# A hybrid attention and SSD layer in float32: attention values move into a later ride

## Chip, cores, metric

One core of one Trainium2 chip. The metric is the device time of one execution in microseconds (us), median of several runs. Engines are called PE (TensorE, matmuls), ACT (ScalarE), DVE (VectorE), POOL (GpSimd) and SP (SyncE).

## What is computed

A decoder layer over 512 tokens of 1024 features. The part that the change touches is the sliding-window attention: 16 query heads, 4 key/value heads, head size 64, blocks of 128 tokens that see themselves and the block before. Cut from the reference:

```python
def banded_sink_attention(q, k, v, sinks):
    ...
    kb, vb = band(k), band(v)
    scores = jnp.einsum('bnqhgd,bnshd->bnhgqs', qb, kb).astype(jnp.float32) * (HEAD_DIM ** -0.5)
    ...
    m = jnp.maximum(scores.max(axis=-1), sink)
    p = jnp.where(valid, jnp.exp(scores - m[..., None]), 0.0)
    denom = p.sum(axis=-1) + jnp.exp(sink - m)
    probs = (p / denom[..., None]).astype(v.dtype)
    out = jnp.einsum('bnhgqs,bnshd->bnqhgd', probs, vb)

def reference(...):
    xn = rmsnorm(h, norm1_w[layer])
    proj = xn @ w_in[layer]
    q, k, v, z, xbc, dt_raw, ga_raw, gs_raw = _split(proj, IN_SPLITS)
    attn = banded_sink_attention(q, k, v, attn_sinks[layer]) @ w_attn_o[layer]
    xbc = jax.nn.silu(causal_dwconv(xbc, ssd_conv_w[layer], ssd_conv_b[layer]))
    ...
```

Around it stand the Mamba-2 mixer (`ssd_chunked`), the gates, a gated MLP with a short convolution, and norms.

## The kernel before

**Chunks and units.** All large matrix products are one list, `CHUNKS`. A chunk is 256 output features over all 512 tokens (in most kinds); it is worked in two *units* of 24 matmuls of 128 x 512. Each product is made in three matmuls, of the high and low parts of operands that are split in two (`three`, L1177 to L1179). For this ACT rounds each chunk's weights to `w_hi` (`split`, L576) and DVE subtracts to get `w_lo` (`split`, L830), one chunk ahead of PE. The weights stand in two slots of 8 KB per partition, so SP loads a chunk when the one two before it is split. Units are numbered here as the table of slots numbers them: unit = 2 x chunk + half. Units 14 to 21 are the kind `bc`, 22 to 25 `xs`, 26 to 29 `z`, 30 to 33 `xs`, 34 to 37 `z`.

**What follows a unit.** A unit goes to PSUM bank 0 or 1 by its half. For `bc` and `xs` ACT writes bias and one tap (L747), DVE adds three taps (L1125, the *taps*), ACT takes tanh (L751), DVE multiplies (L1130). PE may take the bank for the unit two later once the taps are done (`c_tap`). For `z` it is ACT's tanh (L758) and one multiplication on DVE into `sz` (L1137), which frees the bank.

**Rides.** Attention and the Mamba part have small matmuls. They ride along inside the units: `RIDES` holds, for each engine, which stage of which step is put into which slot. PE has two slots per unit (slot 0 after half of the unit's matmuls, slot 1 at its end), ACT and DVE have three (0 ahead of the unit's follow-up, 1 inside it, 2 behind it), POOL one. Every engine works its own list in that order, and waits at each instruction for the semaphores it names; what stands behind a waiting instruction on the same engine waits too.

**Attention steps.** There are 16 steps n, one for a group of four heads and a block of tokens. Steps 2p and 2p+1 are a *pair*, two groups of the same block. The stages of a step, with their lines:

- PE `scores` (L1223), for both steps of a pair at once, in the ride of the even step.
- ACT `own_scores` (L604); DVE `mask_and_max` (L905 to L913); ACT `exponentials` (L610, L613); DVE `probabilities` (L918 to L922, out `probs`).
- PE `probs_t`, transposes (L1232); ACT copies them to `probs_t` (L619).
- DVE `probs_t_own` (L928, out `probs_t_cur`) and POOL `probs_t_prev` (L538) mask that copy for the own and the previous block. Each has two buffers, by n modulo 2. From n = 2 on both wait for `a_pv` (shown as `att_pv`) to reach n // 2: the values of the pair before must have read the buffer.
- PE `values` (L1243), for both steps of a pair at once, in the ride of the odd step, into bank 7. It counts `a_pv` up.
- ACT `attended_hi` (L626, out `a_hi`), DVE `attended_lo` (L937, out `a_lo`), from bank 7.

Scores are made only for even n and values only for odd n; for the other n the ride is empty. Three units carry one pair.

Of the kernel before, what the change touches and what calls it, by code (L numbers as in the profile page):

```python
# [18 lines left out]
ACT = mybir.ActivationFunctionType  # L19
# [62 lines left out]
_n = 0  # L82
# [14 lines left out]
N_ATT = NT * HKV  # L97
# [16 lines left out]
def ride(engine, slot, what, n):  # L114
    RIDES.setdefault((engine, slot), []).append((n, what))
# [8 lines left out]


for _n in range(N_ATT):
    for _e, _w, _v in ATT_STAGES:
        ride(_e, int((2 * AT[("bc", 0)] - 4.5 + 1.5 * _n) * SLOTS[_e]) + _v, _w, _n)
for _n in range(N_SSD):
    for _e, _w, _v in SSD_STAGES:  # L130
        ride(_e, int(first_unit(_n) * SLOTS[_e]) + _v, _w, _n)
for _g in range(NG):
    _n = _g * NT + NT - 1
# [1319 lines left out]
```

## Time and profile before

| | us |
|---|---|
| median of 3 runs | 1051.74 (1051.51 to 1052.51) |
| the profiled execution | 1054.41 |
| its span | 1052.7 |
| PE busy in it | 1025.8 |

The profile is of one execution. Its page gives busy times and the chain of work that ended last; further views list an engine's waits, its instructions in order of time, and busy times by stretches. In the timelines a row gives the start, the length, the instruction and, in brackets, how long the engine stood idle ahead of it and what ended that. Lengths of back-to-back instructions overlap a little, so distances are best taken from start to start.

### The profile page before, as it was taken

The page shows a single profiled execution, that of the slowest core. Times are in us where ns is not written, and L with a number is a line of the kernel's source. Part 1 is how long each engine was busy: PE and PEld are TensorE (multiplying, and loading weights), DVE is VectorE, ACT ScalarE, POOL GpSimd, SP SyncE. Part 2 cuts the span into 40 slices and gives each one's busy share as a digit, 9 for nine tenths or more (in the row PEclk, how much of TensorE's full clock was granted, in tenths as well). Part 3 has the DMA queues.
Part 4 walks back from the last instruction along what each step waited for, and adds up shares of the span by engine and source line. Part 5 has one row for each costly group of instructions (what it writes and reads, how often), then busy time and mean ns, then how long its engine had stood idle before and what let it go on. Part 6 is the DMA issues. An engine that isn't in the chain of part 4 may idle for free.

```text
span 1052.7 us, 13318 instructions
## 1 busy us (share of the span) xinstructions
PE 1025.8 (97%) x4983; PEld 834.4 (79%) x4983; DVE 674.9 (64%) x918; ACT 450.8 (43%) x843; POOL 135.9 (13%) x134
## 2 busy tenths in 40 slices
PE   6999999999999899999999999999999999999997
PEld 6877777777787787878788888898888888888886
DVE  4537998785687786898774444557766666651323
ACT  6235656453445444546452221344444444431132
POOL 3001110111443310224420110000000000000000
PEclk9999999999999999999999999999999999999999
DMA  7622112225556233454435644133233223233222
GB/s 224 124 89 80 63 60 79 81 81 129 146 131 156 85 116 101 130 134 143 124 113 169 230 130 150 40 102 99 86 113 115 84 80 101 81 139 99 86 74 80
DMA packets 123641, 117.01 MB, mean 111 GB/s; under 512 B 21357, under 2 KB 111797, under 8 KB 123589
## 3 DMA queue, kind: packets, MB, share of 16 engines
q1 hardware_dynamic: 95653, 95.26, 28.9%
q10 hardware_dynamic: 25344, 12.59, 4.9%
q0 software_dynamic: 2592, 8.46, 2.2%
q8 instruction: 34, 0.56, 0.2%
q14 instruction: 18, 0.15, 0.1%
HBM read 109.93 MB, written 6.36 MB: 110 GB/s over the span
## 4 chain that ended last, share of the span: by engine, by line
PE 75%; DVE 14%; issue 6%; ACT 2%; POOL 1%; DMA 1%; ACTq 0%; DVEq 0%; SPq 0%; POOLq 0%
PE banks L1177 24%; PE banks L1178 23%; PE banks L1179 23%; DVE conv_acc L1125 3%; DVE w_lo L830 3%; PE banks L1223 1%; PE banks L1275 1%; PE banks L1243 1%; ACT probs L610 1%; POOL xs L553 1%; PE banks L1190 1%; DMA x_nat<-in_x 1%; DVE small L908 1%; DVE scores L905 1%; DVE decay L961 1%
## 5 line engine op out<-in xcount | busy, mean ns | idle before, releaser
L830 DVE TENSOR_TENSOR w_lo<-w_raw,w_hi 128x1024 fp32r<-128x1024 f32 (+1 forms) x166 | 200.1, 1245 | 110.2 <-ACT w_hi L576 108.9
L576 ACT ACTIVATE w_hi<-w_raw 128x1024 fp32r<-128x1024 f32 (+1 forms) x170 | 166.7, 1029 | 115.5 <-PE banks L1179 107.6
L1177 PE MATMUL banks<-xn_hi,w_hi 128*128 128x512 f32 x528 | 215.0, 407 | 0.7 <-DVE w_lo L830 0.5
L1178 PE MATMUL banks<-xn_lo,w_hi 128*128 128x512 f32 x528 | 206.6, 391 | 0.0
L1179 PE MATMUL banks<-xn_hi,w_lo 128*128 128x512 f32 x528 | 206.3, 391 | 0.0
L1177 PE MATMUL banks<-hn_hi,w_hi 128*128 128x512 f32 (+1 forms) x384 | 142.8, 372 | 0.0
L1178 PE MATMUL banks<-hn_lo,w_hi 128*128 128x512 f32 (+1 forms) x384 | 142.6, 371 | 0.0
L1179 PE MATMUL banks<-hn_hi,w_lo 128*128 128x512 f32 (+1 forms) x384 | 142.6, 371 | 0.0
L1177 PEld LDWEIGHTS banks<-xn_hi,w_hi 128*128 128x128 f32 x528 | 99.5, 188 | 32.0 <-issue 11.8
L1179 PEld LDWEIGHTS banks<-xn_hi,w_lo 128*128 128x128 f32 x528 | 99.3, 188 | 21.9
L1178 PEld LDWEIGHTS banks<-xn_lo,w_hi 128*128 128x128 f32 x528 | 99.6, 189 | 19.5 <-issue 1.0
L1178 PEld LDWEIGHTS banks<-hn_lo,w_hi 128*128 128x128 f32 x384 | 72.3, 188 | 12.5
L1177 PEld LDWEIGHTS banks<-hn_hi,w_hi 128*128 128x128 f32 x384 | 72.3, 188 | 12.5
L1179 PEld LDWEIGHTS banks<-hn_hi,w_lo 128*128 128x128 f32 x384 | 72.3, 188 | 12.3
L1177 PE MATMUL banks<-w_hi,act_hi 128*128 128x512 f32 x176 | 68.5, 389 | 0.0
L1178 PE MATMUL banks<-w_lo,act_hi 128*128 128x512 f32 x176 | 68.5, 389 | 0.0
L1179 PE MATMUL banks<-w_hi,act_lo 128*128 128x512 f32 x176 | 68.5, 389 | 0.0
L1125 DVE SCALAR_TENSOR_TENSOR conv_acc<-banks,half_conv,conv_acc 128x511 f32<-128x511 f32 (+2 forms) x72 | 53.8, 747 | 5.1 <-ACT conv_acc L747 3.3
L1177 PE MATMUL banks<-y_hi,w_hi 128*128 128x512 f32 x128 | 50.3, 393 | 0.0
L1178 PE MATMUL banks<-y_lo,w_hi 128*128 128x512 f32 x128 | 49.8, 389 | 0.0
L1179 PE MATMUL banks<-y_hi,w_lo 128*128 128x512 f32 x128 | 49.8, 389 | 0.0
L1004 DVE SCALAR_TENSOR_TENSOR conv_acc<-banks,param_cols,conv_acc 128x511 f32<-128x511 f32 (+1 forms) x44 | 32.8, 747 | 26.1 <-ACT conv_acc L697 23.3
(205 smaller groups left out, 1522.8 us busy)
## 6 DMA issues: line engine op xcount, KB each, us to landing
w_raw<-in_w_in SPq DMA_DIRECT2D x29, 1024.0 KB, 5.2
w_raw<-in_w_up SPq DMA_DIRECT2D x22, 1024.0 KB, 5.0
decay<-acs_scratch ACTq DMA_DIRECT2D x16, 512.0 KB, 5.7
w_raw<-in_w_ssd_o SPq DMA_DIRECT2D x8, 1024.0 KB, 5.9
w_raw<-in_w_down SPq DMA_DIRECT2D x8, 1024.0 KB, 4.9
w_raw<-in_w_in SPq DMA_DIRECT2D x16, 256.0 KB, 4.3
w_raw<-in_w_attn_o SPq DMA_DIRECT2D x16, 256.0 KB, 4.6
decay_off<-acs_scratch ACTq DMA_DIRECT2D x32, 128.0 KB, 3.6
```

The lines of the kernel that those rows point to most:

```text
L553: eng.tensor_tensor(v_, v_, dsk[:, TG * g:TG * g + TG].unsqueeze(2) .broadcast_to([P, TG, P]), ALU.mult).then_inc(d_dxs, 1)
L576: A.activation(whi[:, c % 2, lo_:hi_], raw[:, c % 2, lo_:hi_], ACT.Copy).then_inc(w_rounded, 1)
L610: A.activation(Pr[:, n % 2, j, :], S[:, n % 2, j, :], ACT.Exp, bias=nm[:, n % 2, j:j + 1], accum_out=rsum[:, n % 2, j:j + 1]).then_inc(a_e ...
L830: V.tensor_tensor(wlo[:, c % 2, lo_:hi_], raw[:, c % 2, lo_:hi_], f32(whi[:, c % 2, lo_:hi_]), ALU.subtract).then_inc(w_split, 1)
L905: V.copy_predicated(S[:, k, :, :], mprev[:, :].unsqueeze(1).broadcast_to([P, GQ, P]), prev).then_inc(a_sel, 1)
L908: V.tensor_reduce(mx[:, k, :], S[:, k, :, :], AX.X, ALU.max).then_inc(a_max, 1)
L961: V.tensor_tensor(ag, ag, bncb[:, P:2 * P].unsqueeze(1).broadcast_to([P, HG, P]), ALU.mult).then_inc(d_m, 1)
L1004: V.scalar_tensor_tensor(out=acc[:, back:SEQ], in0=PS[:, 2 * j + u, 0:SEQ - back], scalar=FW(2 - back, j, 2 * it + u), in1=acc[:, back:SEQ ...
L1125: V.scalar_tensor_tensor(out=acc[:, back:SEQ], in0=b[:, 0:SEQ - back], scalar=CW(3 - back, t), in1=acc[:, back:SEQ], op0=ALU.mult, op1=ALU ...
L1177: T.matmul(out_, w[0], m[0], start=first, stop=False)
L1178: T.matmul(out_, w[0], m[1], start=False, stop=False)
L1179: return T.matmul(out_, w[1], m[0], start=False, stop=last)
```

## The change

```diff
 for _n in range(N_ATT):
+    _joined = _n % 2 == 1 and _n + 3 < N_ATT
     for _e, _w, _v in ATT_STAGES:
+        if _joined and _w in ("values", "attended_hi", "attended_lo"):
+            _v += {"PE": 3, "ACT": 4, "DVE": 4}[_e]
         ride(_e, int((2 * AT[("bc", 0)] - 4.5 + 1.5 * _n) * SLOTS[_e]) + _v, _w, _n)
```

For n = 1, 3, 5, 7, 9, 11 the values move by three slots of PE, into the ride that holds the scores of step n + 3, just ahead of them. The two copies of the result move by four slots on ACT and DVE. Steps 13 and 15 stay. All lines behind the edit have numbers higher by 3.

PE, from the end of unit 20 to the middle of unit 22; L1243 are the values of steps 4 and 5 (their inputs are the masked probabilities `probs_t_prev` and `probs_t_cur`), L1223 the scores of steps 8 and 9 (`kT`, `qT`), L1232 the transposes of step 6. Before:

```order
L1179 MATMUL banks<-xn_hi,w_lo 128x512
L1243 MATMUL banks<-probs_t_prev_83,v 64x512
L1243 MATMUL banks<-probs_t_prev_84,v 64x512
L1243 MATMUL banks<-probs_t_cur,v 64x512 x2
L1177 MATMUL banks<-xn_hi,w_hi 128x512
...
L1232 MATMUL banks<-ident,probs 128x128 x4
...
L1179 MATMUL banks<-xn_hi,w_lo 128x512
L1223 MATMUL banks<-kT,qT 128x128 x8
```

The same stretch in the changed kernel:

```order
L1235 MATMUL banks<-ident,probs 128x128 x4
...
L1182 MATMUL banks<-xn_hi,w_lo 128x512
L1246 MATMUL banks<-probs_t_prev_83,v 64x512
L1246 MATMUL banks<-probs_t_prev_84,v 64x512
L1246 MATMUL banks<-probs_t_cur,v 64x512 x2
L1226 MATMUL banks<-kT,qT 128x128 x8
L1180 MATMUL banks<-xn_hi,w_hi 128x512
```

The values that stood alone at the end of unit 20 now stand behind the transposes of step 6, directly ahead of the scores of steps 8 and 9. The other five are alike.

DVE, from the taps of unit 17 to the taps of unit 18 and on to the next mask; `a_lo` is `attended_lo`, `scores` the mask, `probs_t_cur` the masked probabilities of step 4. Before:

```order
L1125 SCALAR_TENSOR_TENSOR conv_acc<-banks,half_conv,conv_acc 128x509 [waits conv_tap]
L937 TENSOR_TENSOR a_lo<-banks,a_hi 128x4x128 [waits att_hi]
L905 COPY_PREDICATED scores<-mask_prev,banks 128x512 [waits att_cur]
...
L1130 SCALAR_TENSOR_TENSOR bc<-conv_tanh,conv_acc 128x512 [waits conv_tanh]
L928 TENSOR_TENSOR probs_t_cur<-probs_t,tri 128x512 [waits att_pv,att_pt]
L830 TENSOR_TENSOR w_lo<-w_raw,w_hi 128x1024 [waits w_rounded] x2
L1125 SCALAR_TENSOR_TENSOR conv_acc<-banks,half_conv,conv_acc 128x511 [waits conv_bias]
```

In the changed kernel:

```order
L1128 SCALAR_TENSOR_TENSOR conv_acc<-banks,half_conv,conv_acc 128x509 [waits conv_tap]
L908 COPY_PREDICATED scores<-mask_prev,banks 128x512 [waits att_cur]
...
L1133 SCALAR_TENSOR_TENSOR bc<-conv_tanh,conv_acc 128x512 [waits conv_tanh]
L931 TENSOR_TENSOR probs_t_cur<-probs_t,tri 128x512 [waits att_pv,att_pt]
L833 TENSOR_TENSOR w_lo<-w_raw,w_hi 128x1024 [waits w_rounded] x2
L1128 SCALAR_TENSOR_TENSOR conv_acc<-banks,half_conv,conv_acc 128x511 [waits conv_bias]
...
L1133 SCALAR_TENSOR_TENSOR bc<-conv_tanh,conv_acc 128x512 [waits conv_tanh]
L940 TENSOR_TENSOR a_lo<-banks,a_hi 128x4x128 [waits att_hi]
L908 COPY_PREDICATED scores<-mask_prev,banks 128x512 [waits att_cur]
```

`a_lo` moved behind the masked probabilities, the split and the taps of unit 18; the masked probabilities kept their place, and still wait for `att_pv`.

## Rows read from the trace of the kernel before

**Rows 1.** The page: busy time by engine, and the chain that ended last.
```profile
PE 1025.8 (97%) x4983; PEld 834.4 (79%) x4983; DVE 674.9 (64%) x918; ACT 450.8 (43%) x843; POOL 135.9 (13%) x134
...
PE 75%; DVE 14%; issue 6%; ACT 2%; POOL 1%; DMA 1%; ACTq 0%; DVEq 0%; SPq 0%; POOLq 0%
```

**Rows 2.** Waits of PE: line, who was waited for, us, times, longest.
```profile
PE banks L1177 <- DVE sz L1137: 0.2, 1, 0.2
```

**Rows 3.** Busy time by stretches: stretch, length, then each engine's busy us (instructions).
```profile
141.00:162.00 21.00, 21.00 (x107) 15.80 (x106) 19.34 (x35) 12.16 (x33) 3.50 (x2) 1.00 0.31 101
```

**Rows 4.** Timeline of DVE: start, length, instruction, [idle before, releaser]; steps 2 to 8.
```profile
104.14 0.69 DVE L928 TENSOR_TENSOR probs_t_cur<-probs_t,tri 128x512 f32<-128x512 f32 x1
...
125.57 0.68 DVE L928 TENSOR_TENSOR probs_t_cur<-probs_t,tri 128x512 f32<-128x512 f32 x1
...
144.42 0.68 DVE L937 TENSOR_TENSOR a_lo<-banks,a_hi 128x512 fp32r<-128x512 f32 x1
...
147.84 0.68 DVE L928 TENSOR_TENSOR probs_t_cur<-probs_t,tri 128x512 f32<-128x512 f32 x1
...
154.15 2.35 DVE L830 TENSOR_TENSOR w_lo<-w_raw,w_hi 128x1024 fp32r<-128x1024 f32 x2
156.42 2.30 DVE L1125 SCALAR_TENSOR_TENSOR conv_acc<-banks,half_conv,conv_acc 128x511 f32<-128x511 f32 x3
158.64 0.68 DVE L928 TENSOR_TENSOR probs_t_cur<-probs_t,tri 128x512 f32<-128x512 f32 x1
...
161.12 0.16 DVE L918 TENSOR_TENSOR small<-small 128x4 f32<-128x4 f32 x1 [1.01 <-ACT small L613]
...
162.14 2.31 DVE L1125 SCALAR_TENSOR_TENSOR conv_acc<-banks,half_conv,conv_acc 128x511 f32<-128x511 f32 x3
```

**Rows 5.** Timeline of PE: scores (L1223), transposes (L1232), values (L1243), matmuls around them.
```profile
106.75 2.00 PE L1223 MATMUL banks<-kT,qT 64*128 64x256 f32 x16
...
111.58 0.60 PE L1232 MATMUL banks<-ident,probs 128*128 128x128 f32 x4
...
149.95 1.16 PE L1223 MATMUL banks<-kT,qT 64*128 64x128 f32 x16
...
159.60 0.39 PE L1179 MATMUL banks<-xn_hi,w_lo 128*128 128x512 f32 x1
159.92 1.08 PE L1243 MATMUL banks<-probs_t_prev,v 128*64 128x512 f32 x4
...
161.79 0.50 PE L1177 MATMUL banks<-xn_hi,w_hi 128*128 128x512 f32 x1
162.13 0.40 PE L1178 MATMUL banks<-xn_lo,w_hi 128*128 128x512 f32 x1
...
164.69 0.60 PE L1232 MATMUL banks<-ident,probs 128*128 128x128 f32 x4
...
170.68 2.00 PE L1223 MATMUL banks<-kT,qT 64*128 64x256 f32 x16
...
191.88 2.00 PE L1223 MATMUL banks<-kT,qT 64*128 64x256 f32 x16
```

**Rows 6.** Timeline of DVE: step 8's masked probabilities, and unit 26's `sz`.
```profile
168.10 0.68 DVE L928 TENSOR_TENSOR probs_t_cur<-probs_t,tri 128x512 f32<-128x512 f32 x1
...
188.20 0.68 DVE L1137 SCALAR_TENSOR_TENSOR sz<-conv_tanh,banks 128x512 f32<-128x512 f32 x1
```

**Rows 7.** Timeline of POOL: two of its 16 masks.
```profile
186.71 1.28 POOL L538 TENSOR_TENSOR probs_t_prev<-probs_t,mask_prev_t 128x512 f32<-128x512 f32 x1 [8.37 <-ACT probs_t L619]
198.07 1.84 POOL L538 TENSOR_TENSOR probs_t_prev<-probs_t,mask_prev_t 128x512 f32<-128x512 f32 x1 [10.07 <-ACT probs_t L619]
```

**Rows 8.** Timeline of DVE beside those two.
```profile
186.74 1.28 DVE L910 TENSOR_TENSOR small<-small 128x4 f32<-128x4 f32 x1
...
198.67 1.78 DVE L928 TENSOR_TENSOR probs_t_cur<-probs_t,tri 128x512 f32<-128x512 f32 x1
```

**Rows 9.** The page: DMA issues, count, KB each, median us to landing.
```profile
w_raw<-in_w_in SPq DMA_DIRECT2D x29, 1024.0 KB, 5.2
```

## Prediction

> **What bounds the kernel now.** I read the page's busy line first: the tensor engine (PE) is busy 97% of the span and the chain that ended last lies on it for 75%, but for 14%, some 147 us, that chain lies on VectorE (DVE) [rows 1]. The list of PE's waits then shows how little PE stands still in the stretch that the change touches: from 97 us to 245 us it waits once, 0.2 us, for `sz` [rows 2]. The table by stretches says why the chain nevertheless runs over DVE: in 141 to 162 us DVE is busy 19.34 of 21.00 us, and nearly all of the rest is one wait per period for ScalarE's exponentials, 1.01 us [rows 3, 4]. PE and DVE are both full there. So there are two questions: what does PE save, and what does the move do to the order in which DVE's work comes free?
>
> I count time in units (half chunks, numbered as the slots count them: unit 14 is the first half of chunk ("bc",0), unit 25 the second half of ("xs",1)). Three units of matmuls carry two attention steps: a period of about 21 us. Pair p is the steps 2p and 2p+1; pairs 0 to 5 are joined, 6 and 7 stay. I call R(p) the moment at which pair p's values are finished.
>
> **What the change gives PE.** No instruction is added or removed. Between plain matmuls the pitch is 0.23 us; into the values it is 0.32 (159.60 to 159.92) and out of them 0.34 (161.79 to 162.13) [rows 5]. Joined to scores, one entry and one exit go, about 0.1 + 0.1 = 0.2 us, so six joins save 6 x 0.18 = 1.1 us. Ends: 0, if the direct step from values to scores costs as much (no row shows that step), and 1.4 us. I take 1.1, since inside the values, between tiles of two shapes, the pitch stays even. The copies `attended_hi` and `attended_lo` (a_hi, a_lo) move in their queues, 0.6 us each; bank 7 is taken again only by the next pair's values, so nobody waits for them where they were.
>
> **What it does to DVE.** The masked probabilities of step 2p+2 are written at L928 into the buffer that pair p's values read, so L928 waits for `att_pv` as well as for its own input. Its place in DVE's queue is unchanged: slot 2 of unit 14+3p, ahead of the next unit's taps. The values it waits for move from the end of unit 14+3p to the middle of unit 16+3p. Before, that half of the wait was always over: for p=3 the values end at 161.79 and L928 of step 8 runs at 168.10 [rows 5, 6]. After, they come just ahead of the scores that now start at 170.68. At p=0 the scores ride is at 106.75; the values (half as many matmuls at block 0, 1.0 us) would start 1.2 us ahead of that and end at 106.6, where L928 of step 2 ran at 104.14 [rows 4, 5]: DVE stands still for 2.5 us with everything queued behind it, the three taps of unit 15, the probabilities of step 3, the low part of the next weights. GpSimd's `probs_t_prev` of the same step has the same wait.
>
> A delay once would be 2.5 us. But it recurs: values of pair p+1 need DVE work queued behind the L928 that waits for pair p. That closes a loop per period, and I compare it with PE's own period.
>
> **The loop with one weight split** (p 0 to 1 and 2 to 3). DVE from L928 of step 6 to the end of the probabilities of step 8: 147.84 to 162.14, 14.3 us; a_lo now comes inside it, +0.6 (L928, of the same size, shows 0.69, of which 0.1 lies under the next instruction) [rows 4]. PE needs these for the transposes at 164.69 and is then 5.99 us from the scores at 170.68; the values add 161.79 - 159.92 = 1.87 [rows 5]. Two handovers of 0.05 to 0.1 us. Loop: 14.9 + 6.0 + 1.9 + 0.1 = 22.9 us. PE's own periods, scores to scores, are (149.95 - 106.75) / 2 = 21.6 and 170.68 - 149.95 = 20.7, less 0.18 [rows 5]. Loss: 1.4 and 2.4 us.
>
> **The loop with two splits** (p 1 to 2). Here the last thing is the taps of unit 20, which free the bank for unit 22: DVE 125.57 to 144.42, 18.85, +0.6 for a_lo, then half a unit, 164.69 - 161.79 = 2.9, of which a clean start saves 0.1, and the values 1.9 [rows 4, 5]: 24.3 with handovers. Then the collision: GpSimd's mask of step 4 is released together with L928 and follows it, and the split behind it has to wait. What such a meeting costs is in the trace: GpSimd 198.07 to 199.91, DVE's L928 behind it 1.78 us instead of 0.69; GpSimd 186.71 to 187.99, DVE's four-column L910 1.28 us instead of 0.16 [rows 7, 8]. I take GpSimd's whole 1.24 us for the split, and 0.5 us for a second meeting, of GpSimd's next mask with L910: 26.1 in all against 21.6 - 0.2 = 21.4. Loss 4.7 us (2.9 without collisions).
>
> The Trainium skill ("SBUF — State Buffer", section "Who interferes with whom") says that a DVE instruction with two SBUF inputs and a GpSimd instruction that reads SBUF exclude each other for a whole instruction, whoever issued first winning. Those two meetings agree with it. By that rule the two-split loops carry the 1.24 us; if the two engines merely shared, they would carry little of it, and the total would be the lower end of the range.
>
> **The loop into the z units** (p 3 to 4). DVE 168.10 to 188.88 (the `sz` that frees the bank for unit 28, the very one PE waits for today): 20.8, less the 1.1 of the L910 meeting, which goes, plus 1.24 and 0.5 as above, a_lo out and in: 21.4; + 2.8 + 1.0 + 0.1 = 25.3 [rows 6, 8]. PE's own: 191.88 - 170.68 = 21.2, less its break and the stall it has now, 20.7 [rows 5]. Loss 4.6 us (2.9 without collisions).
>
> **p 4 to 5**: units 27 to 29 are z units, with one DVE instruction of 0.68 us [rows 6] in place of the taps; no loss. **Behind p=5** DVE has the split between L928 of step 12 and the taps: 0.6 + 1.24 + 2.27 + 2.22 + 1.02 = 7.35 us to the probabilities of step 13, for which PE is ready after scores and half a unit, 111.58 - 106.75 = 4.8 [rows 4, 5]: 2.6 us. Following the same queue to the values of step 13 and the transposes of step 15 adds about 0.9 and 1.2. Here 4.7 us; ends 2 and 6, since it is the longest stretch without a row of its own.
>
> **Sum**: 1.4 + 4.7 + 2.4 + 4.6 + 0 + 4.7 = 17.8, less 1.1 for the breaks and 0.2 for the present stall: +16.5 us. Nothing gives it back: behind 250 us PE is as full as ahead of it, and DVE's lag is all it waits for. The profiled execution took 1054.41 us for a span of 1052.7; its span would become 1069.2. On the median of the runs, 1051.74, that is 1068.2 us. Without any collision the sum is +11; with two more (GpSimd's odd masks meeting the split in the one-split loops, 1.24 each) +19; with the end of the last term, +20.
>
> **Rivals.** (a) *Not slower*: DVE takes the wait in its spare time. For it: DVE has the taps of unit 20 ready at 144.42, 2.6 us before PE starts unit 22 (149.95 less half a unit) [rows 4, 5], and the first wait is just 2.5; PE waits only 0.2 us today. It decides at whether the loop is shorter than PE's period; then only the 1.1 us of the breaks would show, 1050.6 us. Against: the loop is longer in four of five periods, by sums of rows that need no collision, and it would need DVE 2 to 3 us faster per period. (b) *Paid once*: the first wait of 2.5 us is passed on and each later one is covered, because PE itself has become late: +2.5 - 1.1, with a little at the z units up to +6, so 1053 to 1058 us. Against: the lateness of PE delays R(p+1) with it, it doesn't free DVE. (c) *More*: late splits make the next weights' loads and ScalarE's rounding late too, a second loop, since SP loads a chunk only when the chunk in that slot is split. A load lands in 5.2 us and a chunk of two units lasts over 11 [rows 9], so the splits must come some 5 us later than today before this bites, and by the loops they come 3 to 4 us later at most; +20 to +26. (d) The new wait may not be the last one: L928 also waits for ScalarE's copy of the transposes. Then nothing changes but the breaks, (a)'s time. Against: those transposes, at 164.69, stand 6 us ahead of the ride at 170.68 [rows 5], and the copy is one instruction.
>
> **Numbers.** The forecast (loops, +9 to +22): 0.82. (c) 0.04; (b) 0.06; (a) and (d) 0.08, most of it inside 0.2%. A measurement of this kernel can tell about 0.2%, 2.1 us, from no change. Faster by more than that needs a saving of over 2.1 us, twice what the breaks hold: 0.02. Within: 0.06. Slower: 0.92. The range for 8 in 10 takes the no-collision end with a little of the last term's error, +8, to the end with all collisions, +22: 1060 to 1074.
>
> **What would show it.** In the profile after: DVE idle ahead of `probs_t_cur`, ended by PE's values line, six times, together over 10 us; PE waits for `probs` (transposes line), for `conv_acc` and once for `sz`, together 15 to 19 us where there was 0.2; periods between scores of about 23, 26, 23, 25 us; no values alone in their ride between 97 and 205 us; the stretch behind 260 us unchanged in length. Wrong, if PE's waits there stay under 2 us, or if they are named after `w_lo`, or if a period with one split loses as much as one with two (then the collisions are not the difference).

## The result, and the profile after

The changed kernel takes 1071.99 us (median; 1070.42 to 1074.46) where the kernel before takes 1052.12 (1051.51 to 1056.35) in the same rounds: ratio 1.018, 95% interval 1.016 to 1.0199. It is slower by some 19 us by the ratio, 19.9 by the medians. Its profiled execution took 1070.54 us for a span of 1068.8; that of before 1054.41 for 1052.7.

Line numbers after are three higher than before (`probs_t_cur` L931, transposes L1235, values L1246, scores L1226), since the edit adds three lines. The page of the changed kernel, busy time and chain:

```profile
PE 1027.7 (96%) x4983; PEld 835.1 (78%) x4983; DVE 677.2 (63%) x918; ACT 449.2 (42%) x843; POOL 137.9 (13%) x134
...
PE 75%; DVE 14%; issue 6%; ACT 2%; POOL 1%; DMA 1%; DVEq 0%; SPq 0%; ACTq 0%; POOLq 0%
```

Against [rows 1] hardly a digit has moved; a page's shares don't show a stall of 19 us in 1069. The waits do. PE's waits between 97 and 264 us of the changed kernel (line, who was waited for, us, times, longest), where [rows 2] had one of 0.2 us:

```profile
PE banks L1235 <- DVE probs L925: 9.3, 5, 2.6
PE banks L1180 <- DVE conv_acc L1128: 4.5, 2, 2.5
PE banks L1180 <- DVE sz L1140: 0.2, 1, 0.2
```

Together 14.0 us, all of it for DVE. DVE's and GpSimd's own waits in the same stretch name the reason, the values line:

```profile
DVE probs_t_cur L931 <- PE banks L1246: 25.8, 6, 7.0
```
```profile
POOL probs_t_prev L541 <- PE banks L1246: 87.6, 6, 15.9
```

So PE waits for DVE, and DVE, six times, for PE's moved values. The first turn of that loop on PE's timeline (start, length, instruction, idle before and releaser):

```profile
105.30 1.08 PE L1246 MATMUL banks<-probs_t_cur,v 128*64 128x512 f32 x4
106.31 2.00 PE L1226 MATMUL banks<-kT,qT 64*128 64x256 f32 x16
...
119.12 0.50 PE L1180 MATMUL banks<-xn_hi,w_hi 128*128 128x512 f32 x1 [1.94 <-DVE conv_acc L1128]
...
122.63 0.66 PE L1235 MATMUL banks<-ident,probs 128*128 128x128 f32 x4 [0.49 <-DVE probs L925]
...
130.56 2.00 PE L1226 MATMUL banks<-kT,qT 64*128 64x256 f32 x16
...
138.07 0.66 PE L1235 MATMUL banks<-ident,probs 128*128 128x128 f32 x4 [2.57 <-DVE probs L925]
...
156.58 1.16 PE L1226 MATMUL banks<-kT,qT 64*128 64x128 f32 x16
...
169.40 0.50 PE L1180 MATMUL banks<-xn_hi,w_hi 128*128 128x512 f32 x1 [2.52 <-DVE conv_acc L1128]
...
181.73 2.00 PE L1226 MATMUL banks<-kT,qT 64*128 64x256 f32 x16
```

and on DVE's:

```profile
106.50 0.69 DVE L931 TENSOR_TENSOR probs_t_cur<-probs_t,tri 128x512 f32<-128x512 f32 x1 [4.14 <-PE banks L1246]
107.11 2.31 DVE L1128 SCALAR_TENSOR_TENSOR conv_acc<-banks,half_conv,conv_acc 128x511 f32<-128x511 f32 x3
...
113.39 3.45 DVE L833 TENSOR_TENSOR w_lo<-w_raw,w_hi 128x1024 fp32r<-128x1024 f32 x2
...
130.75 0.69 DVE L931 TENSOR_TENSOR probs_t_cur<-probs_t,tri 128x512 f32<-128x512 f32 x1 [3.50 <-PE banks L1246]
131.36 3.42 DVE L833 TENSOR_TENSOR w_lo<-w_raw,w_hi 128x1024 fp32r<-128x1024 f32 x2
...
140.62 0.55 DVE L913 TENSOR_TENSOR small<-small 128x4 f32<-128x4 f32 x1
...
163.67 3.45 DVE L833 TENSOR_TENSOR w_lo<-w_raw,w_hi 128x1024 fp32r<-128x1024 f32 x2
```

The values end at about 106.3, DVE's L931 runs at 106.50 having stood still 4.14 us, and the taps (L1128) behind it are late for PE. The split L833 takes 3.42 to 3.45 us where it took 2.35 [rows 4]. The reason is on GpSimd's timeline: each long split has a mask beside it.

```profile
114.19 1.57 POOL L541 TENSOR_TENSOR probs_t_prev<-probs_t,mask_prev_t 128x512 f32<-128x512 f32 x1 [5.87 <-ACT probs_t L622]
130.79 1.77 POOL L541 TENSOR_TENSOR probs_t_prev<-probs_t,mask_prev_t 128x512 f32<-128x512 f32 x1 [15.03 <-PE banks L1246]
```

**Where the time went**, as periods from scores to scores (us; starts of the scores lines of pairs 1 to 6):

| | 1 to 2 | 2 to 3 | 3 to 4 | 4 to 5 | 5 to 6 | to the last values |
|---|---|---|---|---|---|---|
| loop, as predicted | p 0 to 1 | p 1 to 2 | p 2 to 3 | p 3 to 4 | p 4 to 5 | behind p=5 |
| before | 21.59 | 21.61 | 20.73 | 21.20 | 21.59 | 30.26 |
| after | 24.25 | 26.02 | 25.15 | 25.35 | 21.35 | 34.50 |
| difference | +2.66 | +4.41 | +4.42 | +4.15 | -0.24 | +4.24 |

With the first scores 0.44 us earlier (106.31 for 106.75) that is +19.2 us at the last values (243.73 before, 262.93 after). The spans differ by 16.1 only. Three us come back behind the attention, in two steps. PE at the same three instructions, in the kernel before and then in the changed one:

```profile
360.69 0.38 PE L1282 MATMUL banks<-ones,y_sq_sum 128*128 128x1 f32 x2 [1.74 <-POOL y_sq_sum L563]
...
368.28 1.09 PE L1275 MATMUL banks<-decay,xdt 128*64 128x128 f32 x16 [0.99 <-DVE decay L961]
...
402.46 1.95 PE L1289 MATMUL banks<-group_rstd_diagonals,ones 128*128 128x512 f32 x2 [2.06 <-DVE group_rstd_diagonals L879]
```
```profile
378.41 0.38 PE L1285 MATMUL banks<-ones,y_sq_sum 128*128 128x1 f32 x2 [0.27 <-POOL y_sq_sum L566]
...
386.00 1.09 PE L1278 MATMUL banks<-decay,xdt 128*64 128x128 f32 x16 [2.60 <-DVE decay L964]
...
420.18 1.12 PE L1292 MATMUL banks<-group_rstd_diagonals,ones 128*128 128x512 f32 x2 [2.05 <-DVE group_rstd_diagonals L882]
```

At the first the changed kernel waits 0.27 us instead of 1.74, and its lag falls from 19.2 to 17.72 us. Whether that comes of the change isn't shown; the kernel before with the buffers of experiment 1 waits 0.25 there. Behind it, in the kernel before, the PE clock falls for eight matmuls from 361.76 on (granted clock 0.52 from 361.7 to 365.2), but PE then waits 1.61 us less for `decay`, and the lag is still 17.72: that drop costs nothing. Behind the third, at 402.46, the clock falls again in the kernel before and not in the changed one. No later wait makes that good, and the lag falls to the 16.1 of the spans.

The changed kernel has three such drops inside the attention. PE behind the wait at 138.07:

```profile
139.77 0.63 PE L1181 MATMUL banks<-xn_lo,w_hi 128*128 128x512 f32 x1
```
```profile
139.40:142.80 3.40, 3.40 (x10) 2.67 (x9) 3.26 (x7) 0.40 (x1) 1.27 (x1) 0.53 0.01 3
```

A matmul lasts 0.63 instead of 0.39, the pitch is 0.43 instead of 0.23, and the granted clock in the stretch is 0.53: nearly all of it at the lower of the two levels (1.2 of 2.4 GHz). Eight matmuls at 0.20 more are 1.6 us of PE's time. What that costs the kernel is another matter (experiments 2 and 4).

### The profile page after: what moved, and what is told of

It is laid out like the page before. It is cut to its first block, busy times and chain, and to the rows that moved or that the text cites. A ratio compares the mean times of both kernels' runs of the same rounds, so it can differ in the third digit from the quotient of the medians.

```text
span 1068.8 us, 13318 instructions
## 1 busy us (share of the span) xinstructions
PE 1027.7 (96%) x4983; PEld 835.1 (78%) x4983; DVE 677.2 (63%) x918; ACT 449.2 (42%) x843; POOL 137.9 (13%) x134
## 4 chain that ended last, share of the span: by engine, by line
PE 75%; DVE 14%; issue 6%; ACT 2%; POOL 1%; DMA 1%; DVEq 0%; SPq 0%; ACTq 0%; POOLq 0%
PE banks L1180 24%; PE banks L1182 23%; PE banks L1181 23%; DVE w_lo L833 4%; DVE conv_acc L1128 3%; PE banks L1246 1%; PE banks L1278 1%; POOL xs L556 1%; DMA x_nat<-in_x 1%; DVE probs L925 1%; PE banks L1193 1%; PE banks L1235 1%; DVE decay L964 1%; PE banks L1266 0%; PE banks L1226 0%
## 5 line engine op out<-in xcount | busy, mean ns | idle before, releaser
L833 DVE TENSOR_TENSOR w_lo<-w_raw,w_hi 128x1024 fp32r<-128x1024 f32 (+1 forms) x166 | 205.9, 1280 | 108.4 <-ACT w_hi L579 107.1
L1128 DVE SCALAR_TENSOR_TENSOR conv_acc<-banks,half_conv,conv_acc 128x511 f32<-128x511 f32 (+2 forms) x72 | 53.7, 746 | 4.2 <-ACT conv_acc L750 2.5
L754 ACT ACTIVATE conv_tanh<-conv_acc 128x512 f32<-128x512 f32 x24 | 15.2, 632 | 85.2 <-DVE conv_acc L1128 85.2
```

Of the source, the lines that this page charges most:

```text
L754: A.activation(cth[:, u, :], cacc[:, u, :], ACT.Tanh).then_inc(c_tanh, 1)
L833: V.tensor_tensor(wlo[:, c % 2, lo_:hi_], raw[:, c % 2, lo_:hi_], f32(whi[:, c % 2, lo_:hi_]), ALU.subtract).then_inc(w_split, 1)
L1128: V.scalar_tensor_tensor(out=acc[:, back:SEQ], in0=b[:, 0:SEQ - back], scalar=CW(3 - back, t), in1=acc[:, back:SEQ], op0=ALU.mult, op1=ALU ...
```

## The experiments

My theory: DVE's wait for the moved values, at L931 with everything queued behind it, makes a loop that is longer than PE's period; meetings with GpSimd lengthen it. The rivals: GpSimd's same wait does it; the moved copies do; the delay is paid once; the meetings are all of it.

### 1. The wait taken away on both engines

Odd pairs but the last get a second set of buffers for the masked probabilities, so nobody waits for the values just ahead.

```diff
+        ptc_b = sb("probs_t_cur_b", [P, 2, GQ, P], 120)
+        ptp_b = [sb(f"probs_t_prev_b{i}", [P, GQ, P], o) for i, o in enumerate((124, 126))]
...
-                        if n >= 2:
-                            eng.wait_ge(a_pv, n // 2)
+                        if values_before(n):
+                            eng.wait_ge(a_pv, values_before(n))
```

Here `values_before(n)` is the pair before last (7 for the last pair); the same wait is changed on GpSimd. Experiment 2 is the kernel before with the same edit.

> The change, with a second set of buffers for the masked probabilities (own and previous block), used by the odd pairs but the last, so that step 2p+2 no longer waits for the values of pair p but for those of pair p-1. Theory (the wait on the moved values stops DVE, with its queue behind it): PE's waits for probs and conv_acc between 97 and 260 us fall from 14 us to under 1 us, and the time to 1050.5 to 1052 us, just under the kernel before, by the six breaks of 0.24 us. Rival (the joined ride itself, or the later copies of the result, cost the time): 1068 to 1074 us, as the change.

> The kernel before with the same second set of buffers. There the wait on the values is always over when its turn comes, so both theories expect 1051 to 1053 us, no difference. A gain here would mean that the buffers do something else than lift the new wait.

Measured: 1054.47 us, ratio to before 1.0027 (1.0013 to 1.0041); and 1052.46, 1.0006 (0.9997 to 1.0015) for the kernel before with the buffers. So 17 of the 20 us go with the wait, and the buffers themselves cost nothing that can be measured. But my expectation was 1050.5 to 1052. PE waited, besides 0.49 us for the probabilities, twice in that kernel where I had expected none:

```profile
158.94 0.50 PE L1191 MATMUL banks<-xn_hi,w_hi 128*128 128x512 f32 x1 [0.94 <-DVE conv_acc L1139]
...
188.79 0.50 PE L1191 MATMUL banks<-xn_hi,w_hi 128*128 128x512 f32 x1 [1.31 <-DVE sz L1151]
```

### 2. Which engine's wait

The same second set on DVE alone, then on GpSimd alone.

```diff
+        ptc_b = sb("probs_t_cur_b", [P, 2, GQ, P], 120)
...
-                        V.tensor_tensor(ptc[:, n % 2, :, :], pt[:, :, :], tri[:, :].unsqueeze(1).broadcast_to([P, GQ, P]),
+                        V.tensor_tensor((ptc_b if second_set(n) else ptc)[:, n % 2, :, :], pt[:, :, :], tri[:, :].unsqueeze(1).broadcast_to([P, GQ, P]),
```

> The change with the second set of buffers for DVE's masked probabilities alone; GpSimd's still wait for the moved values. Theory: DVE's wait is the cause, GpSimd's costs only a meeting on DVE now and then: 1051 to 1054 us. Rival (GpSimd's late mask is what holds the values and ACT's next copy): 1060 us or more.

> The change with the second set of buffers on DVE alone, once more and with more rounds, for its interval against the kernel before. Theory: the joins' 1.4 us less about 0.7 us of waits for DVE that show up as PE comes earlier: 0.999, 1050.5 to 1052 us. Rival (the six joins save nothing that can be measured): 1052 to 1053 us.

> The change with the second set of buffers for GpSimd's mask of the previous block alone; DVE's masked probabilities still wait for the moved values. Theory: DVE's wait stays, so the loss stays; only the meetings of GpSimd's even steps with the splits behind that wait go (three times about 1.1 us, at the places with two splits and behind the last join), while those of the odd steps with the other splits stay: 1066 to 1070 us. Rival (GpSimd's wait is half of the cause): under 1062 us.

Measured: DVE alone free 1051.33, ratio 0.999 (0.998 to 1.0), and again 1051.47, 0.9993 (0.9984 to 1.0002); GpSimd alone free 1068.1, 1.0146 (1.013 to 1.0162). Lifting GpSimd's wait is worth 4 us, lifting DVE's all of it. With DVE alone free GpSimd still waits nearly as long as in the changed kernel (87.6 us there), and it costs nothing:

```profile
POOL probs_t_prev L552 <- PE banks L1257: 81.7, 6, 15.0
```

PE's waits between 97 and 264 us, DVE free first, then GpSimd free:

```profile
PE banks L1191 <- DVE conv_acc L1139: 0.7, 1, 0.7
PE banks L1246 <- DVE probs L936: 0.5, 1, 0.5
```
```profile
PE banks L1246 <- DVE probs L936: 6.8, 7, 1.5
PE banks L1191 <- DVE conv_acc L1139: 5.6, 3, 2.5
PE banks L1191 <- DVE sz L1151: 1.3, 1, 1.3
```

It also accounts for most of the miss of experiment 1. That kernel's periods are 21.3, 21.3, 22.41, 22.38, 21.3 us, with DVE alone free 21.3, 21.3, 22.22, 20.44, 21.3. The third has grown in both; there the split takes 3.45 us (153.21 and 153.92), as in experiment 3. They part in the fourth, by 1.94, where the `sz` wait of 1.31 stands. In the first kernel two four-column instructions of DVE (L924) take 1.12 us at 166.05 and 1.25 at 176.76, beside masks at 165.85 and 176.71; with DVE alone free the masks fall elsewhere and L924 takes 0.16.

GpSimd alone free came as expected, three meetings fewer: its periods are 24.25, 24.93, 25.15, 24.31, 21.30 us, so the second and fourth are shorter than the changed kernel's by 1.09 and 1.04, and the stretch to the last values by 1.07. The split at 130.53 takes 2.35 us again. PE in the second period:

```profile
136.17 0.66 PE L1246 MATMUL banks<-ident,probs 128*128 128x128 f32 x4 [1.50 <-DVE probs L936]
...
145.35 0.66 PE L1246 MATMUL banks<-ident,probs 128*128 128x128 f32 x4 [0.33 <-DVE probs L936]
...
149.84 0.50 PE L1191 MATMUL banks<-xn_hi,w_hi 128*128 128x512 f32 x1 [1.09 <-DVE conv_acc L1139]
```

There is no clock drop here, and none in the fourth period (the third keeps its drop); yet both periods are shorter by one meeting only. In place of the 1.6 us at the lower clock PE waits 0.33 and 1.09 us more for DVE. So the changed kernel's drops at 139.4 and 190.6 cost next to nothing: DVE sets these periods, and PE spent at the lower clock what it would have waited.

### 3. The copies alone

```diff
-        if _joined and _w in ("values", "attended_hi", "attended_lo"):
+        if _joined and _w in ("attended_hi", "attended_lo"):
```

> The kernel before with only the two copies of the attention result moved by four slots on ACT and DVE; the values stay where they were. Theory: the copies are late for nobody (the next values take the bank a period later): 1051.5 to 1054 us. Rival (the move of the copies on DVE's full queue is what costs): 1057 us or more.

Measured 1054.58 us, 1.0022 (1.0012 to 1.0031): at the upper end, and no longer nothing. The periods are 21.59, 21.61, 21.88, 21.4, 21.59: the third has grown by 1.15. PE, then DVE, then GpSimd of that kernel:

```profile
160.77 1.08 PE L1246 MATMUL banks<-probs_t_prev,v 128*64 128x512 f32 x4 [1.10 <-DVE probs_t_cur L931]
```
```profile
154.43 3.45 DVE L833 TENSOR_TENSOR w_lo<-w_raw,w_hi 128x1024 fp32r<-128x1024 f32 x2
```
```profile
155.21 1.59 POOL L541 TENSOR_TENSOR probs_t_prev<-probs_t,mask_prev_t 128x512 f32<-128x512 f32 x1 [8.49 <-ACT probs_t L622]
```

and GpSimd of the kernel before, at the same step:

```profile
155.45 2.20 POOL L538 TENSOR_TENSOR probs_t_prev<-probs_t,mask_prev_t 128x512 f32<-128x512 f32 x1 [8.41 <-ACT probs_t L619]
```

Before, the mask started at 155.45 with the split's second instruction presumably under way (the two last 154.15 to 156.50 [rows 4]), and it was the mask that took long, 2.20 us. The two traces are best compared from the scores at 106.75 and 106.43. So counted, the mask comes 0.08 us later with the copies moved, and the split 0.60 later, the length of the `a_lo` that now stands ahead of it (151.97); now the mask falls into the split's first instruction, the split takes 3.45 and the mask 1.59. Half a microsecond decides which engine pays. The two grown periods, 1.15 and 0.20, are 1.35 us; the rest of the 2.3 I haven't placed.

### 4. Without the meetings

GpSimd's mask is cut from 128 to 8 of its columns per head, in the changed kernel and in the kernel before; the rest of its buffer stays zero, so most of the attention over the previous block is left out.

```diff
-                            eng.tensor_tensor(ptp_of[n % 2][:, :, :], pt[:, :, :],
-                                              mprevT[:, :].unsqueeze(1).broadcast_to([P, GQ, P]),
+                            eng.tensor_tensor(ptp_of[n % 2][:, :, 0:8], pt[:, :, 0:8],
+                                              mprevT[:, 0:8].unsqueeze(1).broadcast_to([P, GQ, 8]),
```

> The change with GpSimd's mask of the previous block cut to 8 of 128 columns per head, the rest of its buffers left zero: part of the attention over the previous block is left out. Everything waits as in the change, but GpSimd's 1.3 us instruction is gone. Theory (the loop is DVE's wait plus its queue, with some 1.15 us added at six weight splits by meetings with GpSimd): the splits take 2.35 us again, the five slow periods shrink to about 23.0, 24.8, 23.5, 24.2 us, and the time falls to 1062 to 1067 us. Rival (the meetings only fill time in which DVE would wait anyway): 1069 us or more.

> The kernel before with the same cut of GpSimd's mask (the same part of the attention is left out). PE there waits 0.2 us on DVE, so there is next to nothing to gain: 1050.5 to 1052.5 us under both theories. It is the base for the run with the cut in the changed kernel.

Measured: 1064.39 us, 1.0108 (1.0091 to 1.0125), and 1051.34, 0.9989 (0.9979 to 0.9998). The join then costs 1064.39 - 1051.34 = 13.0 us instead of 19.9. The loop without a meeting is two thirds of the loss; meetings, and what hangs on them, 6.8 us. DVE's split and PE's waits with the small mask:

```profile
130.72 2.41 DVE L836 TENSOR_TENSOR w_lo<-w_raw,w_hi 128x1024 fp32r<-128x1024 f32 x2
```
```profile
PE banks L1238 <- DVE probs L928: 6.2, 6, 1.6
PE banks L1183 <- DVE conv_acc L1131: 3.5, 3, 1.5
PE banks L1183 <- DVE sz L1143: 1.3, 1, 1.3
```

The periods are 23.20, 24.59, 23.23, 23.97, 21.30: shorter than the changed kernel's by 1.05, 1.43, 1.92, 1.38 and 0.05. No wait is over 1.6 us, and between 97 and 265 us the clock never falls. So the 6.8 us could hold both the meetings and the three clock drops. The periods part the two. The first, without a drop in either kernel, gives the meeting alone, 1.05 us. The second, 1.43, is that meeting and the 0.39 of a four-column instruction (0.55 for 0.16 at 140.62), and the fourth is alike: nothing is left for their drops, as in experiment 2. Only the third, 1.92, holds some 0.9 us more, with the drop at 170.2. So of the 6.8 us about 0.9 is the clock, an estimate from these differences.

### 5. One join at a time

```diff
-    _joined = _n % 2 == 1 and _n + 3 < N_ATT
+    _joined = _n == 3
```

and the same with `_n == 9`, the join into the z units.

> Only the values of steps 2 and 3 are joined (to the scores of step 6); all others stand as before. Theory: one wait of DVE of about 3 us and one meeting at the split behind it are passed on through a DVE queue that has no slack until the z units, so one join costs 2 to 4.5 us: 1054 to 1056.5 us. Rival (a single delay is absorbed, and only the recurrence at every pair costs): 1051 to 1052.5 us.

> Only the values of steps 8 and 9 are joined (to the scores of step 12). The DVE work behind their wait is that of z units, one instruction in place of the taps. Theory: DVE waits about 3 us there and catches up before PE needs it; the time is that of before less one break, 1051 to 1052.5 us. Rival (each joined ride costs PE the same, wherever it stands): 1054 to 1056 us.

Measured: `_n == 3` 1058.81, 1.0051 (1.0034 to 1.0067), over the 1054 to 1056.5 expected; `_n == 9` 1051.3, 0.9987 (0.9977 to 0.9996), a gain. PE with the one join at step 3:

```profile
134.76 1.12 PE L1235 MATMUL banks<-ident,probs 128*128 128x128 f32 x4 [2.57 <-DVE probs L925]
...
164.35 1.08 PE L1246 MATMUL banks<-probs_t_prev,v 128*64 128x512 f32 x4 [1.33 <-DVE probs_t_cur L931]
```

Its periods are 21.35, 25.75, 22.11, 21.19, 21.58: +4.1 in the joined one, with a clock drop at 134.9 behind the wait, and +1.4 in the next, where a split takes 3.45 us (158.02). No later wait of that period takes the drop up, so here it does add to the wait. Where no taps stand behind the wait (step 9) DVE stands still too, 4.24 us at 191.09, and yet the join pays: the fourth period is 20.54 instead of 21.20, the `sz` stall of [rows 2] gone with it. So the cost isn't in the join itself but in what is queued behind DVE's wait.

### 6. The queued work put ahead of the wait

If that is the cause, no buffer is needed: it is enough that the waiting instruction stands behind the split in DVE's queue. Steps 2, 4 to 12, four slots later; once with the joins and once without.

```diff
         if _joined and _w in ("values", "attended_hi", "attended_lo"):
             _v += {"PE": 3, "ACT": 4, "DVE": 4}[_e]
+        if _w == "probs_t_own" and _n % 2 == 0 and 2 <= _n <= N_ATT - 4:
+            _v += 4
```

> The change, and DVE's masked probabilities of steps 2, 4, ... 12 moved by four DVE slots too, from ahead of the next unit's taps to behind the split; no buffer is added. Theory (what costs is what is queued behind the wait, not the late buffer): by that slot the values are done, DVE does not stop, PE's waits between 97 and 260 us fall below 3 us, and the time is 1050.5 to 1053.5 us. Rival (the mask itself is needed that early, since ACT's next copy of the transposes waits for it): 1057 us or more.

> The kernel before with DVE's masked probabilities of steps 2, 4, ... 12 moved by four DVE slots, and no value joined. It tells whether the gain of the version with both comes from the joins. Theory (the six joins save 0.24 us of PE each, DVE's order alone nothing, as PE has no wait there to lose but 0.2 us): 1051.5 to 1053 us, the time of before. Rival (the new order on DVE is what saves): 1050 to 1051.2 us.

Measured: with the joins 1050.87 us, 0.9984 (0.9974 to 0.9993), the lowest median here and the only kernel with all six joins whose interval lies below the kernel before; without them 1053.62, 1.0008 (0.9999 to 1.0017). The later slot alone gains nothing, so the gain is the joins': 0.9976, some 2.5 us between the two, each against the kernel before in its own rounds, which leaves about 1.4 us of uncertainty either way. The traces show 1.1 us of it up to the last values, about what the shorter entries hold; the rest isn't placed. DVE of the first, where the changed kernel stood still 4.14 us:

```profile
110.05 2.35 DVE L835 TENSOR_TENSOR w_lo<-w_raw,w_hi 128x1024 fp32r<-128x1024 f32 x2
112.32 0.68 DVE L933 TENSOR_TENSOR probs_t_cur<-probs_t,tri 128x512 f32<-128x512 f32 x1
```

No idle time ahead of L933, and PE's only wait between 97 and 264 us is:

```profile
PE banks L1237 <- DVE probs L927: 0.5, 1, 0.5
```

## Why the prediction was right, and where it missed

The forecast was 1068.2 us in 1060 to 1074; the median is 1071.99. The sign, the mechanism and the place are those of the forecast. By its own steps:

- **What PE saves.** Predicted 0.18 us a join, where its own rows give 0.20. The last period of the changed kernel, which has no wait, is 21.35 for 21.59, and the freed kernels show 21.3: 0.24 to 0.29 a join. The direct step costs nothing extra. Slightly under-sized.
- **The copies at nothing.** Missed. "Nobody waits for them where they were" is true and beside the point: `a_lo` shifts DVE's split by its 0.6 us, and a mask then beats the split. Experiment 3 has 2.3 us for it.
- **The first wait.** The values' end was forecast at 106.6 and L931 ran at 106.50, but the wait was 4.14 us and not 2.5: DVE had reached it already at 102.36 (in this execution): `a_lo` was out of its queue, and a four-column instruction that had taken 1.24 us beside a mask (L910 at 102.11 before) took 0.16. A longer wait of DVE at an unchanged release; it costs nothing more.
- **Loops with one split**, 22.9 us each: missed. They took 24.25 and 25.15. The prediction had GpSimd's odd mask meeting the split there only in the upper end of the range; the splits at 113.39 and 163.67 both took 3.45 for 2.35. The small mask's 23.20 and 23.23 are the loop without that, within 0.3 of the 22.9. The second has in addition a clock drop, at 170.2 behind the wait of 2.52 us, which stood in no term and costs some 0.9 us. The prediction named "a period with one split loses as much as one with two" as a sign against it, and that came: +4.42 and +4.41. What it refutes is that the two-split loop alone carries meetings; that meetings matter, experiment 4 shows.
- **The loop with two splits**, 26.1: measured 26.02. The meeting at 131.36 (3.42) and the small one with a four-column instruction (0.55 for 0.16 at 140.62; 0.5 had been allowed) are there. The clock drop at 139.4, which stood in no term, lies in the same period but takes the place of waits (experiment 2), so the agreement isn't owed to it.
- **The loop into the z units**, 25.3: measured 25.35, with a wait of 2.57 at 189.24; the drop at 190.6 behind it costs as little as the one at 139.4.
- **p 4 to 5**: no loss, right; 0.24 gained.
- **Behind p=5**: 4.7 predicted, 4.24 measured, of which PE's waits of 2.57 (235.94) and 1.12 us (256.86) are 3.7.

```profile
189.24 0.66 PE L1235 MATMUL banks<-ident,probs 128*128 128x128 f32 x4 [2.57 <-DVE probs L925]
...
235.94 0.66 PE L1235 MATMUL banks<-ident,probs 128*128 128x128 f32 x4 [2.57 <-DVE probs L925]
...
256.86 0.66 PE L1235 MATMUL banks<-ident,probs 128*128 128x128 f32 x4 [1.12 <-DVE probs L925]
```

- **The sum.** +16.5 predicted, +19.2 at the last values. The profiled spans differ by 16.1, close to the forecast partly by luck: "nothing gives it back" didn't hold, since behind the attention 1.5 us came back in a shorter wait for GpSimd and 1.6 in a clock drop that only the kernel before had. Over all runs the medians differ by 19.9. Of the changed kernel's four, the two longer ones (1073.44 and 1074.46) have the lower granted clock, 0.991 and 0.989 for 0.993 and 0.995. PE's waits were forecast at 15 to 19 us; they are 14.0, since two clock drops took the place of about 1.4 us of waiting each. "Without any collision +11" adds up to 11.8 from the prediction's own terms; with the small mask it is 13.0.
- **The rivals.** (a), the wait in DVE's spare time, falls to PE's 14.0 us of waits for DVE, and (d), the wait not being the last one, to DVE's 25.8 us for the values. (b), paid once, falls to the six waits of DVE and to four periods of five that are longer; in experiment 5 one join alone costs 5.4 us by its ratio, nearly all that (b) had for six. (c), late loads, isn't seen: no wait named after `w_lo` is in PE's list. GpSimd's own wait falls to experiment 2.

The collision rule that the forecast rested on is now better shown. A GpSimd mask released while DVE runs L931 (130.75) goes next, at 130.79, and the split behind takes 1.1 us longer; a mask that comes late for the split waits itself, 2.20 us long [155.45 before]. That is what the Trainium skill ("SBUF — State Buffer", section "Who interferes with whom") states: a DVE instruction with two SBUF inputs contends with a GpSimd instruction that reads SBUF, the port pair that they share is an exclusive lock, and the order of issue decides who blocks. The trace agrees, with those numbers.

## What to carry to other kernels

When a producer is moved later, look not only at who waits for it but at what is queued behind the waiting instruction on its engine, and whether the moved work needs any of it: if so, the delay closes a loop and is paid every period. The cheap remedy is to put the waiting instruction behind that work in its own queue (here four slots, 1050.87 us), rather than to add a buffer. Free first the engine that is on the loop. Freeing GpSimd too was 3 us worse here than freeing DVE alone, because of where its masks then fell; another kernel may differ.

## What the runs showed of the hardware that was not expected

**A short wait of PE can cost twice, but often doesn't.** After a wait of 2.52 to 2.57 us the granted clock fell to its lower level at 139.4, 170.2 and 190.6, for eight matmuls or so, about 1.6 us each. It didn't after the 2.57 us wait at 235.94. In the kernel before it fell behind waits of 1.74 us (360.69) and 2.06 us (402.46), and in the changed one it stayed full behind a wait of 2.05 us (420.18) at the same instruction as the latter. The wait for `decay` is 2.60 us both in the kernel before with the buffers (366.40), where the clock fell, and in the changed kernel with them (367.32), where it didn't. The length of the wait doesn't decide alone, and what else does isn't shown here.

A drop costs only what no later wait takes up: next to nothing for those at 139.4, 190.6 and 361.8, some 0.9 us for the one at 170.2, all of its 1.6 us for the one at 403. For a forecast it means a term of 0 to 1.6 us for each wait of about 2 us, nearer 0 where PE has to wait again for the same queue. Mine had no such term.

**A mask of GpSimd of 1.3 us makes a pair of DVE instructions 1.1 us longer**, 2.35 to 3.45, if it is released just ahead of them or during the first of them (the splits at 113.39, 131.36 and 163.67 above); and a shift of half a microsecond, by a copy of 0.6 us elsewhere, is enough to turn it on.
